# Both attentions as one single-buffered chain inside the diff key stage, with turns made by transposes

### What is the reference?

```python
h = rms_norm(x, norm_mix_g[l])
proj = h @ w_in[l]                                    # 512 x 2048 @ 2048 x 9752
k_cmp = compress_blocks(groups(kc, G), cmp_pe_k[l], cmp_w1_k[l], cmp_w2_k[l])
v_cmp = compress_blocks(groups(vc, G), cmp_pe_v[l], cmp_w1_v[l], cmp_w2_v[l])
o_nsa = nsa_mixer(q_n, k_cmp, v_cmp, ksl, vsl, kw, vw, nsa_gates, table_nsa)
a1 = masked_softmax(einsum('bhqd,bhkd->bhqk', q1b, k1) * scale + bias, mask)
a2 = masked_softmax(einsum('bhqd,bhkd->bhqk', q2b, k2) * scale + bias, mask)
o_d = einsum('bhqk,bhkd->bhqd', a1 - lam * a2, v)     # v = v_d, of h
o_d = rms_norm(o_d, diff_head_g) * (1.0 - lam_init)
mixed = (g_a * (o_nsa @ w_up_nsa[l]) + g_b * (o_d @ w_up_diff[l])) @ w_out[l]
x = x + mixed
h = rms_norm(x, norm_ff_g[l])
x = x + (silu(a) * b) @ w_ff_out[l]                   # a, b = split(h @ w_ff_in)
return rms_norm(x, norm_final_g)
```

### What was edited?

The stream is reordered: the diff keys come head by head (four blocks of 2 units, in two PSUM banks instead of four), and behind the C, K and V units (9 of them among 28 own units) they lie among Q3 and G2 to G5 (20 own units). Both attentions are one list of 12 slots that begins three halves after V and runs through this stage, a diff head taking its turn four halves after its keys. A slot has one bank (`acc[2]`), one buffer `p` (logits are written to it and the exp is done in place) and one `pt`; the next scores wait on `slot_free`. The steps are placed by a table of TensorE times for a half (`PE_US`). PX follows among G6, UN0, UN1 and G7. Turns of Q, G and VD are 128-column transposes, and VectorE adds the high and the low part by a `tensor_reduce` on the way out; G leaves by VectorE instead of ScalarE. Buffers move, and the residual `x2` is loaded again from HBM (0.5 MB).

```diff
-def mixed_stream(keys, own):
+def spread(keys, own, lead):
 
     own = [(kind, n, 1) for kind, n, units in own for _ in range(units)]
     keys = [(kind, n, 1) for kind, n, units in keys for _ in range(units)]
-    pieces, gaps = [], len(keys) - 1
+    pieces, gaps = [], len(keys) - 1 + lead
     for i, piece in enumerate(keys):
-        pieces += [piece] + own[len(own) * i // gaps:len(own) * (i + 1) // gaps]
+        behind = own[len(own) * i // gaps:len(own) * (i + 1) // gaps]
+        pieces += behind + [piece] if lead else [piece] + behind
     return pieces
 
 
-GATES_EARLY = 1
-GATES_RAW = 5
-_own = [("Q", 2, 4), ("W1", 0, 4), ("Q", 3, 4), ("W1", 1, 4), ("Q", 0, 4), ("Q", 1, 4)] + [("G", n, 4) for n in range(GATES_EARLY)]
-STREAM = ([("C", 0, 3)] + mixed_stream([("C", 0, 1), ("K", 0, 4), ("V", 0, 4), ("KD", 0, 4), ("KD", 1, 4)], _own)
-          + [("G", n, 4) for n in range(GATES_EARLY, GATES_RAW)]
-          + [("PX", 0, 1), ("G", 5, 4), ("PX", 1, 1), ("G", 6, 4), ("PX", 2, 1), ("G", 7, 4), ("PX", 3, 1), ("UN", 0, 2), ("UN", 1, 2)]
+STREAM = ([("C", 0, 3)]
+          + spread([("C", 0, 1), ("K", 0, 4), ("V", 0, 4)],
+                   [("Q", 0, 4), ("W1", 0, 4), ("Q", 1, 4), ("W1", 1, 4), ("Q", 2, 4), ("G", 0, 4), ("G", 1, 4)], False)
+          + spread([("KD", d, 2) for d in range(DH)], [("Q", 3, 4)] + [("G", n, 4) for n in range(2, 6)], True)
+          + [("G", 6, 4), ("UN", 0, 2), ("PX", 0, 1), ("UN", 1, 2), ("PX", 1, 1), ("G", 7, 1), ("PX", 2, 1), ("G", 7, 1), ("PX", 3, 1), ("G", 7, 2)]
           + [("VD", n, 2) for n in range(DH)] + [("UN", 2, 2), ("UN", 3, 2)] + [("UD", n, 2) for n in range(4)]
           + [("O", n, 4) for n in range(4)] + [(k, n, 4) for n in range(DFF // COLS) for k in ("FA", "FB")]
           + [("FO", n, 11) for n in range(4)])
...
-KV_END = LAST["KD", 1]
+KV_END = LAST["KD", DH - 1]
+BANKS = {b: 2 if b[0] == "KD" else 4 for b in KV}
+ACC_BASE = {b: sum(BANKS[c] - 1 for c in KV[:KV_NO[b]]) for b in KV}
+PE_US = {"C": 5.5, "K": 5.5, "V": 5.5, "KD": 5.5, "PX": 2.75}
+END_US = [0.0]
+for _b, _part in HALF_OF:
+    END_US.append(END_US[-1] + PE_US.get(_b[0], 0.95))
+
+
+def later(half, us):
+
+    h = half + 1
+    while END_US[h + 1] - END_US[half + 1] < us:
+        h += 1
+    return h
+
+
+def slots():
+
+    found, h, tiles, heads = [], LAST["V", 0] + 3, list(range(TILES)), list(range(DH))
+    while tiles or heads:
+        if heads and (h >= LAST["KD", heads[0]] + 4 or not tiles):
+            kind, n = "d", heads.pop(0)
+            h = max(h, LAST["KD", n] + 4)
+        else:
+            kind, n = "n", tiles.pop(0)
+        back = later(h, 4.5)
+        found.append((kind, n, h, back))
+        h = later(back, 2.2)
+    return found
+
+
+SLOTS = slots()
+SLOT_NO = {slot[:2]: i for i, slot in enumerate(SLOTS)}
...
+    for kind, n, h, back in SLOTS:
+        put(dve, h + 3, "logits", (kind, n))
+        put(act, h + 4, "exp", (kind, n))
+        if kind == "d":
+            put(pe, h, "d_scores", n)
+            put(dve, h + 4, "d_scale", n)
+            put(pe, back, "d_fold", n)
+            put(act, back + 3, "a_hi", n)
+            put(dve, back + 3, "a_lo", n)
+        else:
+            put(pe, h, "scores", n)
+            put(dve, h + 4, "scale", n)
+            put(pe, back, "transposes", n)
+            put(act, back + 3, "transposes", n)
+            v = later(back, 2.2)
+            put(pe, v, "values", n)
+            if n % 2 == 1:
+                put(act, v + 3, "o_hi", n // 2)
+                put(dve, v + 3, "o_lo", n // 2)
+    assert back + 3 < FIRST["PX", 0] and v < FIRST["UN", 0]
+    for n in range(2 * KT // 4):
+        put(act, max(h + 5, LAST["G", n] + 8), "sigmoid", n)
+    assert LAST["G", 7] + 8 < FIRST["UD", 0]
...
-        z = [at(f"z{n}", [P, S], R_H + 32 * KB + 2 * KB * n) for n in range(2)]
-        p = [at(f"p{n}", [P, S], R_H + 36 * KB + 2 * KB * n) for n in range(2)]
-        pt = [at(f"pt{n}", [P, NT, P], R_H + 40 * KB + 2 * KB * n) for n in range(2)]
...
-        a_hi = at("a_hi", [P, NT, DH * OWN], R_H + 28 * KB, F32R)
-        a_lo = at("a_lo", [P, NT, DH * OWN], R_H + 60 * KB, F32R)
...
-        kd_t = at("kd_t", [P, 2 * DH, S], R_KV + 32 * KB)
-        y_hl = at("y_hl", [P, KT, DH, P], R_KV + 16 * KB, F32R)
+        kd_t = at("kd_t", [P, 4, S], R_KV + 32 * KB)
+        p = at("p", [P, S], R_KV + 40 * KB)
+        pt = at("pt", [P, NT, P], R_KV + 42 * KB)
+        on_hl = at("on_hl", [P, NH, P], R_KV + 44 * KB, F32R)
...
+                    for n in range(banks):
                         if kt == 0 and KV_NO[b] > 0:
                             pe.wait_ge(acc_free[n], KV_NO[b])
-                        columns = slice(a * COLS + n * P, a * COLS + (n + 1) * P)
+                        columns = slice(a * wide + n * P, a * wide + (n + 1) * P)
...
                 for j in range(2 if b[0] in ("W1", "VD") else 4):
+                    if b[0] in ("Q", "G", "VD"):
+                        t = nc.tensor.transpose(tw[:, j * P:(j + 1) * P], tw_in[n % 2][:, j * P:(j + 1) * P], ident)
+                        continue
                     t = mm(tw[:, j * OWN:(j + 1) * OWN], tw_in[n % 2][:, j * P:(j + 1) * P], twice[:, 0:OWN], start=True, stop=True)
...
             def d_scores_step(d):
 
-                if d == 0:
-                    pe.wait_ge(turn_used, TAKEN_NO["Q", 3] + 1)
-                    for n in range(4):
-                        pe.wait_ge(acc_free[n], len(KV))
-                if d >= 2:
-                    pe.wait_ge(d_z_ready, d - 1)
+                slot = SLOT_NO["d", d]
+                pe.wait_ge(turn_used, TAKEN_NO["Q", 2 + d // 2] + 1)
+                for n in range(2):
+                    pe.wait_ge(acc_free[n], KV_NO["KD", d] + 1)
+                pe.wait_ge(slot_free, slot)
                 for side in range(2):
-                    t = mm(acc[d % 2][side * OWN:(side + 1) * OWN, :], q_t[:, NH + 2 * d + side, :], kd_t[:, 2 * d + side, :],
+                    t = mm(acc[2][side * OWN:(side + 1) * OWN, :], q_t[:, NH + 2 * d + side, :], kd_t[:, 2 * (d % 2) + side, :],
                            start=True, stop=True)
-                t.then_inc(d_scores_done, 1)
+                t.then_inc(scores_done, 1)
 
             def d_fold_step(d):
 
                 if d == 0:
                     pe.wait_ge(fold_ready, 1)
-                pe.wait_ge(d_p_scaled, d + 1)
-                if d > 0:
-                    pe.wait_ge(a_lo_ready, d)
+                pe.wait_ge(p_scaled, SLOT_NO["d", d] + 1)
                 for kt in range(NT):
-                    t = mm(acc[2][:, kt * OWN:(kt + 1) * OWN], p[d % 2][:, kt * P:(kt + 1) * P], fold[:, :], start=True, stop=True)
-                t.then_inc(a_done, 1)
+                    t = mm(acc[2][:, kt * OWN:(kt + 1) * OWN], p[:, kt * P:(kt + 1) * P], fold[:, :], start=True, stop=True)
+                t.then_inc(p_turned, 1)
 
             def px_turn_step(n):
                 pe.wait_ge(px_ready, 2 * n + 2)
                 if n == 0:
-                    pe.wait_ge(pt_ready, TILES)
+                    pe.wait_ge(slot_free, len(SLOTS))
...
             def scores_step(u):
-                j, g = u // 2, u // 2 // (PAIRS // NG)
+                j, g, slot = u // 2, u // 2 // (PAIRS // NG), SLOT_NO["n", u]
+                pe.wait_ge(turn_used, TAKEN_NO["Q", j // 2] + 1)
                 if u == 0:
-                    pe.wait_ge(turn_used, TAKEN_NO["Q", 1] + 1)
+                    for n in range(4):
+                        pe.wait_ge(acc_free[n], KV_NO["V", 0] + 1)
                     pe.wait_ge(kvc_ready, 2)
                     pe.wait_ge(bias_landed, 16 * 3)
-                if u < 2:
-                    pe.wait_ge(d_z_ready, DH - 1 + u)
-                else:
-                    pe.wait_ge(z_ready, u - 1)
+                if slot > 0:
+                    pe.wait_ge(slot_free, slot)
                 q = q_t[:, 2 * j:2 * j + 2, :]
-                mm(acc[u % 2][:, :], q, k_t[:, NG * (u % 2) + g, :], start=True, stop=True).then_inc(scores_done, 1)
+                mm(acc[2][:, :], q, k_t[:, NG * (u % 2) + g, :], start=True, stop=True).then_inc(scores_done, 1)
                 if u % 2 == 0:
                     if j > 0:
                         pe.wait_ge(pct_ready, j)
                     mm(misc[:, 0:NC_], q, kc_t[:, g * NC_:(g + 1) * NC_], start=True, stop=False)
                     mm(misc[:, 0:NC_], cbias[:, 2 * j:2 * j + 2, :], ident[0:NC_, 0:NC_], start=False, stop=True)\
-                        .then_inc(scores_done, 1)
+                        .then_inc(comp_done, 1)
...
             def transposes_step(u):
-                pe.wait_ge(p_scaled, u + 1)
-                if u > 0:
-                    pe.wait_ge(pt_ready, u)
-                else:
-                    pe.wait_ge(a_lo_ready, DH)
+                pe.wait_ge(p_scaled, SLOT_NO["n", u] + 1)
                 if u % 2 == 0:
                     pe.wait_ge(pc_scaled, u // 2 + 1)
```

(151 more changed lines are left out.)

103 lines of the change are left out of this document (37 added, 66 removed).

### Where does the old version spend its time?

The page is one execution under the profiler, slowest core; times in us unless marked ns, Lnnn a source line. Parts: engine busy times, 40 slices in busy tenths (PEclk is TensorE's granted clock), DMA queues, the critical chain, the costliest instruction groups (busy, mean ns, idle before and its releaser), DMA issues.

```text
span 968.5 us, 10000 instructions; the slowest of 8 cores (960.1 to 968.5 us)
## 1 busy us (share of the span) xinstructions
PE 844.5 (87%) x3792; PEld 626.0 (65%) x3792; DVE 699.8 (72%) x772; ACT 617.1 (64%) x751; POOL 7.7 (1%) x17
## 2 busy tenths in 40 slices
PE   7999999999999999998878788877788787777875
PEld 6688888888887778776755465555455555444543
DVE  3665574444547987888888887887787778877775
ACT  3665453433445876877767776777777677666764
POOL 1000000010000000000000000000000000000000
PEclk8999999999999999999899989999999999999998
DMA  8985647579458868999999999999999999999994
GB/s 258 334 271 196 212 169 227 186 180 319 172 186 273 282 240 277 312 323 337 299 331 334 338 303 334 335 343 338 339 338 344 328 339 342 336 328 341 338 318 141
DMA packets 39855, 279.45 MB, mean 289 GB/s; under 512 B 4659, under 2 KB 4659, under 8 KB 7168
## 3 DMA queue, kind: packets, MB, share of 16 engines
q1 hardware_dynamic: 38592, 273.76, 85.1%
q0 software_dynamic: 1216, 5.06, 2.1%
HBM read 278.22 MB, written 0.58 MB: 288 GB/s over the span
## 4 chain that ended last, share of the span: by engine, by line
PE 40%; DMA 37%; DVE 13%; ACT 7%; issue 2%; SPq 1%; DVEq 0%; ACTq 0%
DMA raw<-in_stream 37%; PE acc L499 22%; DVE w_lo L1012 11%; PE ob L550 9%; ACT w_hi L800 6%; PE acc L529 2%; PE ob L511 2%; PE tw L634 1%; PE acc L732 1%; PE acc L700 1%; DVE fu L1255 0%; PE acc L662 0%; DVE sums L1243 0%; PE misc L597 0%; DVE y_hl L1142 0%
## 5 line engine op out<-in xcount | busy, mean ns | idle before, releaser
L1012 DVE TENSOR_TENSOR w_lo<-raw,w_hi 128x1024 fp32r<-128x1024 f32 x504 | 601.0, 1221 | 205.9 <-ACT w_hi L800 204.5
L800 ACT ACTIVATE w_hi<-raw 128x1024 fp32r<-128x1024 f32 x504 | 512.7, 1052 | 255.0 <-DMA raw<-in_stream 141.7
L550 PE MATMUL ob<-w_lo,h_hl 128*128 128x512 f32 x352 | 156.5, 445 | 55.7 <-DVE w_lo L1012 52.1
L550 PEld LDWEIGHTS ob<-w_lo,h_hl 128*128 128x128 f32 x352 | 67.3, 191 | 119.6 <-DVE w_lo L1012 110.2
L550 PE MATMUL ob<-w_hi,h_hl 128*128 128x512 f32 x352 | 141.0, 401 | 0.0
L499 PE MATMUL acc<-h_hi,w_lo 128*128 128x512 f32 x256 | 101.8, 398 | 7.3 <-DVE h_lo L1019 5.9
L550 PE MATMUL ob<-w_lo,f_hl 128*128 128x512 f32 x176 | 79.0, 449 | 30.4 <-DVE w_lo L1012 30.3
L499 PE MATMUL acc<-h_lo,w_hi 128*128 128x512 f32 x256 | 100.2, 391 | 0.0
L499 PE MATMUL acc<-h_hi,w_hi 128*128 128x512 f32 x256 | 100.2, 391 | 0.0
L550 PE MATMUL ob<-w_lo,own_hl 128*128 128x512 f32 x192 | 80.4, 419 | 0.1
L550 PEld LDWEIGHTS ob<-w_lo,f_hl 128*128 128x128 f32 x176 | 33.5, 190 | 66.6 <-DVE w_lo L1012 62.3
(11 more groups left out here) (200 smaller groups left out, 809.6 us busy)
## 6 DMA issues: line engine op xcount, KB each, us to landing
raw<-in_stream SPq DMA_DIRECT2D x248, 1024.0 KB, 8.4
raw<-in_stream SPq DMA_DIRECT2D x8, 512.0 KB, 9.9
x_nat<-in_x_rows SPq DMA_DIRECT2D x2, 2048.0 KB, 37.8
x_t<-in_x_turned SPq DMA_DIRECT2D x3, 1024.0 KB, 20.8
bias<-bias_d POOLq DMA_DIRECT2D x4, 512.0 KB, 23.1
own_nat<-in_own_rows POOLq DMA_DIRECT2D x1, 1024.0 KB, 11.6
gain_row<-in_mix_gain POOLq DMA_DIRECT2D x1, 1024.0 KB, 6.8
x_t<-in_x_turned SPq DMA_DIRECT2D x2, 256.0 KB, 9.3
```

The source lines that it names most:

```text
L550: t = mm(ob[OWN_NO[b] % 2][:, :], left_kt, w[i][:, a * COLS:(a + 1) * COLS], start=kt == 0 and step == 0, stop=kt == TILES_OF.get(b[0], KT ...
L800: A(w_hi[half % HL][:, :], raw[u % RAW][:, c:c + HALF], ACT.Copy).then_inc(hi_ready, 1)
L1012: V.tensor_tensor(w_lo[half % HL][:, :], raw[half // 2 % RAW][:, c:c + HALF], w_hi[half % HL][:, :].bitcast(F32), ALU.subtract).then_inc(l ...
```

### What were the times without the change?

| what | value |
|---|---|
| time, median of 3 runs | 972.59 us (971.5 to 974.51) |
| profiled execution, its own time | 970.35 us |
| its span on the slowest core | 968.5 us |
| busy: PE, DVE, ACT | 844.5, 699.8, 617.1 us |
| HBM read | 278.22 MB, 288 GB/s over the span |
| chain that ended last | PE 40%, DMA 37%, DVE 13%, ACT 7% |

### What was predicted before the run?

TensorE was taken as the limit to about 404 us, the stream only near 400 us. Work of 420 plus 536 us gave a 956 us span, 12 less; waits of 3 and 2 us left about 7: 965 us, range 956 to 977.

### Faster or slower?

Change in run time: +3.6%.

The changed kernel takes 1006.75 us (median of 4 runs, 1005.71 to 1014.06) beside 973.55 us for the kernel before. The ratio is 1.0364 with an interval of 1.0301 to 1.0428: it is slower by some 35 us. In some executions of any kernel the cores of a die show a lower clock and the time is some per cent longer: the ratios leave these out, as one of 1008.5 us among the four of the kernel before. The span of the profiled execution is 1003.8 us. The first lines are the busy slices of the page after, in the form of the page before (a slice is 25.1 us here).

What follows compares the result with a forecast made beforehand.

Steps and rivals of the forecast that it cites:

- turns by transposes: Turns of Q, G and VD: 0.44 us of TensorE each instead of 0.84, taking off 5 us for 12 turns.
- 420 us of work: TensorE's own work up to the point behind UN1, G7 and PX3 (84 units): 425 us, less 5 us for turns.
- a time of arrival, 404 us: Calibration on the old kernel: PX2 ends at 398.22 + 5.72 = 404 us with 75 of 252 units done.
- The remaining 168 units: The stream behind the 84th unit: 168 x 3.19 = 536 us, at the rate of the old kernel's last 177 units.
- the denser first stretch or the first VD unit: 28 own units among 9 key units, or the first VD unit, find their input late: 2 us lost.
- The strongest slower way named: Each slot costs TensorE 1.5 us at two hand-overs, 18 us in all: about 979 us; slower by over 0.3% had 0.19.
- The gain that was hoped for: Packing G6, UN0, UN1, G7 with PX until TensorE and stream are balanced: a span 12 us less than before.
- 956 us: Predicted span of the whole kernel: 420 us to the 84th unit plus 536 us for the rest, before waits.
- 968.5 us: The old kernel's end in the calibration, from which 404 us was taken to give 564.5 us for 177 units.
- 965 us: The predicted time of the changed kernel, about 7 us gained after waits; 956 to 977 us held 8 in 10.
- Twelve times 0.3 us: Single-buffered slots: TensorE waits 0.3 us for ScalarE or VectorE at each of 12 slots, put at 3 us.

### Why was the prediction wrong?

- **What was right: the work, in part by luck.** The prediction said that moving attention and gates removes no TensorE work and that turns by transposes save 5 us, for 420 us of work up to the point where both orders have done the same 84 units (behind the blocks UN1, G7 and PX3). At full clock that work measures 416.8 us in the changed kernel and 418.4 us in the old one; with the turns made by matmuls again it was 420.7 us, so the transposes save 3.9 us. The nearness of 420 to 416.8 is partly luck: the 420 was added up from a time of arrival, 404 us, in which 6.4 us of waiting for the first inputs and a stretch at the lower clock are contained, and the 416.8 leaves these out. The remaining 168 units were put at 536 us (3.19 us each). To the end of the program they took 533.8 us, and 531.3 us before (medians of the cores), so little is lost there.
- **The step that failed: TensorE's work was taken for the time.** The prediction gave 2 us for "the denser first stretch or the first VD unit". The stretch alone costs 26 us: with nothing of the change but the 28 own units spread among 9 key and value units instead of 17, the old kernel took 1001.6 us against 975.8 us on the same chip (ratio 1.0255, of the change's 1.0364). This is the main cause. The old profile had TensorE busy for 40.00 of 40 us, and from that nothing could be read about how close it was to waiting. The reserve was the long key halves: a key half takes TensorE 5.5 us and VectorE 1.22 us to convert, so that VectorE could pause for some 4 us in each, and the change moved such halves out of this stretch. The prediction's reading that the DMA engines stood at 0.57 up to 404 us was also that of one stretch, 120 to 160 us: from 200 to 240 us they stood at 0.97. Thinned to 20 own units, the changed kernel took 995.25 us (ratio 1.0183).
- **How the 26 us arise.** Three stalls. Two are at the steps that build the compression blocks, where VectorE and ScalarE convert next to nothing from 71.9 to 80.1 us and again from 117.3 to 125.4 us, while own halves are used up at 0.91 us each and VectorE alone needs 1.22 us for one. This is read from the traces; no run moved the block steps by themselves. One stall is where 2 MB of bias loads meet the stream: a unit took 21.22 us to land instead of the median 8.6. With these loads begun behind the V blocks this stall went (TensorE busy 20.00 us of 180 to 200 us, instead of 14.23) and the dense stretch ended 6.5 us earlier; the ratio of this kernel to the old one fell from 1.0255 to 1.0215, which is within the intervals. In the old order the same loads left TensorE busy for all of 200 to 240 us. The Trainium skill (DMA: Bandwidth & Descriptors, Queues, rings and completion order) states that a DMA engine takes turns between its queues, packet by packet; the trace agrees in that the software queue had 23.1% of the engines' time from 160 to 200 us while the stream's units came late.
- **The clock added to the price.** Each stall went with a stretch at the lower of TensorE's two levels, 1.2 and 2.4 GHz: in 180 to 200 us the mean granted clock was 0.74, and 48 key matmuls took 13.94 us instead of 11.14. Up to the 84th unit the changed kernel has 24.8 us more of idle time and 19.5 us more of busy time at the lower level, which costs half of that, 9.8 us; less 1.6 us of work this makes 33 of the 35 us. The prediction had no term for it. The Trainium skill (TensorE: Matmul & The Clock Gate, Part 1: The HAM clock gate) states that TensorE's clock is 1.2 GHz when cold and 2.4 GHz when kept busy; the trace agrees at the three stalls, where the clock fell within or right behind pauses of 4.0, 5.6 and 4.9 us in all on the slowest core, but one more fall, at 68.3 us, came without a pause, near the end of 32 matmuls of 24 columns.
- **The strongest slower way named was the wrong one.** It was said that every single-buffered slot could cost 1.5 us, 18 us in all, giving 979 us. In fact TensorE showed no such wait at nine of the twelve hand-overs. Three cost 6.7 us together, because VectorE copied a key block out of PSUM ahead of the slot's scale. With the scale put ahead of the copy 4.8 us of these went, and the 84th unit was reached at 458.8 us instead of 465.2. By the times alone (1004.71 us, ratio 1.0289) this saving can't be told apart from the spread. It is the second part of the loss: 26.5 us at this unit for the dense stretch and 6.4 us for these hand-overs, of 35.0.
- **The gain that was hoped for.** The 12 us were to come from packing the last heavy pieces until TensorE and the stream are balanced. But most of them were no reserve: TensorE's work to the 84th unit is 418.4 us in the old kernel and it arrived there at 430.2 us, with 9.3 us idle, 6.4 of which lie in its first stretch, nearly all while the first inputs landed. Only some 3 us could have been packed away, beside the 3.9 us of the turns.
- **Slips in the sum.** 956 us was a span, to be held against 968.5 us, and 965 us is the time, 972.6 us, less 7: the sum passes from one measure to the other without saying so. Twelve times 0.3 us is 3.6 and not 3 us. Neither matters beside 35 us.

What stays open: what each of the two block steps costs by itself; about 2 us of the 35 at the 84th unit, which is no more than such sums are good for (some 2.5 us); and why the thinner kernel and the one with the scale ahead of the key copy took 530 us from that unit to the conversion of the last one, instead of 523. Part of this may be the chip: from 500 to 950 us the DMA engines moved 329 to 331 GB/s in all the experiments' profiles, 333 in the old and 334 in the changed kernel's.

### What carries over to other kernels?

An engine that is busy for 100% of a stretch hides how much slack its feeders have there. Before packing light work between heavy work, take the longest pause of each feeder (a step of 8 us on the converting engines, a 2 MB load on another queue), and ask whether the buffers last through it at the rate of the light pieces: here four halves of 0.91 us did not. On a stretch bound by TensorE, price each stall with what the clock takes behind it, and put bulk loads and long steps beside heavy pieces.

### What did the runs show of the hardware?

The time that TensorE's clock spent at its lower level grew with small stalls. On the slowest core three pauses, each in two parts close together, of 4.0, 5.6 and 4.9 us between 76 and 195 us of otherwise nearly full work, went each with 3.4 to 10.2 us at the lower level; over the first 40 units of the stream the clock stood there for 29.0 us, busy or idle, against 6.8 us before (medians of the cores). The clock also fell without a pause: at 66 to 70 us, near or right behind the end of 32 matmuls of 24 columns (0.27 us each), on five of eight cores of the kernel before. And loads on another queue delayed the stream where no slack was left: 2.1 MB are worth 6.3 us at the 334 GB/s that the DMA engines moved from 20 to 40 us, and moving them away brought the end of the first 40 units forward by 6.5 us; one unit of the stream that met them landed 12.6 us later than the median (21.2 against 8.6 us). In the kernel before the same loads cost TensorE nothing (busy 40.00 us of 200 to 240 us).
